# Feed-forward norms of a two-layer backbone: the squares added by VectorE ahead of one ones matmul

### What is the reference?

```python
def rmsnorm(x, g):
    x = x.astype(jnp.float32)
    return x * lax.rsqrt(jnp.mean(x * x, axis=-1, keepdims=True) + EPS) * g

def layer(x, cond, s0_h, s0_r, pos, p):
    ...
    h = rmsnorm(x, p["norm_mix"]) * (1.0 + sc_m) + sh_m
    y, S_a, S_b = token_mixers(h, p, s0_h, s0_r, pos)
    x = x + g_m * y
    h = rmsnorm(x, p["norm_ffn"]) * (1.0 + sc_f) + sh_f
    gate, up = jnp.split(h @ p["w_up"], 2, axis=-1)
    x = x + g_f * ((jax.nn.silu(gate) * up) @ p["w_down"])
    return x, S_a, S_b
```

### Which lines change?

For all norms but n1 the eight squares are added by VectorE: the first addition takes squares 0 and 1, the others the sum so far in f32 (`sqs`) and the next square; the last writes bf16 (`sq16`), and TensorE multiplies that once by the matrix of 1/1024. An addition is placed one residual after its square's, the seventh behind the last residual. The buffer of a square comes free with its addition (`nsa`) where before it was the matmul (`nmm`). The single matmul stands where the eighth stood.

```diff
     def norm(key):
         for kc in range(KC):
             C.add("nsd" if vector_square(key, kc) else "nsq", (key, kc))
-            C.add("nmm", (key, kc))
+            if key[0] == "n1":
+                C.add("nmm", (key, kc))
+            elif kc > 0:
+                C.add("nsa", (key, kc))
+        if key[0] != "n1":
+            C.add("nmm", (key, KC - 1))
...
+        def squares_taken(key, kc):
+
+            n = sq_n[(key, kc)]
+            if key[0] == "n1":
+                return [("nmm", n - 3)] if n >= 4 else []
+            if n < 2 or squares[n - 2][0][0] == "n1":
+                return []
+            k, c = squares[n - 2]
+            return [("nsa", C("nsa", (k, max(c, 1))))]
...
             def square_sum(key, kc):
-                if kc == 0 and key in prev_norm:
+                if kc == (0 if key[0] == "n1" else KC - 1) and key in prev_norm:
                     pw.wait_ge(s["nrs"], C("nrs", prev_norm[key]))
...
+                if key[0] != "n1":
+                    if kc == KC - 1:
+                        pw.wait_ge(s["nsa"], C("nsa", (key, kc)))
+                        pe.matmul(pj[3 + side[key]][:, :], lhsT=ones1024[:, :], rhs=sq16[side[key]],
+                                  start=True, stop=True).then_inc(s["nmm"], 1)
+                    return
...
+            def square_adds(key, kc):
+
+                if kc == 0:
+                    return
+                vw.wait_ge(s["nsq"], C("nsq", (key, kc)))
+                if kc > 1:
+                    vw.wait_ge(s["nsa"], C("nsa", (key, kc - 1)))
+                elif key in prev_sum:
+                    vw.wait_ge(s["nsa"], C("nsa", (prev_sum[key], KC - 1)))
+                if kc == KC - 1 and key in prev_norm and prev_norm[key][0] != "n1":
+                    vw.wait_ge(s["nmm"], C("nmm", (prev_norm[key], KC - 1)))
+                ve.tensor_tensor(out=sq16[side[key]] if kc == KC - 1 else sqs, in0=square_of(key, 0) if kc == 1 else sqs,
+                                 in1=square_of(key, kc), op=ALU.add).then_inc(s["nsa"], 1)
...
                         for f in range(KC):
                             residual(("out", l, i, f), l, c, 2)
+                            if f > 0:
+                                square_adds(("n2", l, i), f - 1)
+                        square_adds(("n2", l, i), KC - 1)
...
                             residual(("dn", l, i, f), l, c, 5)
+                            if f > 0:
+                                square_adds(("nn", l, i), f - 1)
...
+                        square_adds(("nn", l, i), KC - 1)
```

More of the change, by code:

```diff
@@ L768, in build_program @@
         sqn = [KT[2][:, :, :].rearrange("p a b -> p (a b)"), sb("sqn_s", [128, TB], BF16)[:, :]]
+        sqs = sb("sqs_s", [128, TB], F32)[:, :]
+        sq16 = [sb("sq16_%d_s" % i, [128, TB], BF16)[:, :] for i in range(2)]
         sqn1 = [sqh[:, :], sqn[1], och[:, :], KT[3][:, :, :].rearrange("p a b -> p (a b)")]
@@ L832, in square_of @@
             return sqn1[n % 4] if key[0] == "n1" else sqn[n % 2]
-        def square_free(key, kc):
-            return sq_n[(key, kc)] - (3 if key[0] == "n1" else 1)
+        def squares_taken(key, kc):
[6 more added lines that the diff above has]
+            return [("nsa", C("nsa", (k, max(c, 1))))]
         def modcol(l, c, comp, kc):
@@ L944, in build_program @@
         roped = [k[1] for k in C.of if k[0].startswith("rope_in")]
-        squares = [k[1] for k in C.of if k[0] == "nmm"]
+        squares = [(k, kc) for k in [k[1] for k in C.of if k[0] == "nrs"] for kc in range(KC)]
         applied = [k[1] for k in C.of if k[0] == "nt"]
@@ L954, in build_program @@
             prev_norm.update(before([k for k in norms if side[k] == sd]))
+        prev_sum = before([k for k in norms if k[0] != "n1"])
         def norm_block(key):
@@ L999, in square_sum @@
             def square_sum(key, kc):
-                if kc == 0 and key in prev_norm:
+                if kc == (0 if key[0] == "n1" else KC - 1) and key in prev_norm:
                     pw.wait_ge(s["nrs"], C("nrs", prev_norm[key]))
-                if kc == 0 and key[0] == "n2" and key[2] == 0:
+                if kc == KC - 1 and key[0] == "n2" and key[2] == 0:
                     for p in last_wide[key[1]]:
@@ L1438, in square @@
             def square(key, kc):
-                if square_free(key, kc) > 0:
-                    aw.wait_ge(s["nmm"], square_free(key, kc))
+                for name, value in squares_taken(key, kc):
+                    aw.wait_ge(s[name], value)
                 if key[0] == "n1":
@@ L1990, in vector_squares @@
             def vector_squares(key, kc):
-                if square_free(key, kc) > 0:
-                    vw.wait_ge(s["nmm"], square_free(key, kc))
+                for name, value in squares_taken(key, kc):
+                    vw.wait_ge(s[name], value)
                 xk = "x_in%d" % x_buffer(-1, key[2])
```

### Where does the old version spend its time?

One profiled execution on the slowest core, in us unless ns is written; L12 is line 12 of the kernel. 1 busy time (PEld: TensorE's weight loads), 2 busy tenths in 40 slices (PEclk: granted clock), 3 DMA queues, 4 the chain that ended last, 5 costly groups with the idle time before them and its releaser, 6 DMA issues.

```text
span 2629.4 us, 48250 instructions; the slowest of 8 cores (2605.5 to 2629.4 us)
## 1 busy us (share of the span) xinstructions
PE 2268.2 (86%) x15722; PEld 1187.7 (45%) x15992; DVE 1310.4 (50%) x2588; ACT 1284.7 (49%) x2112; POOL 833.8 (32%) x938
## 2 busy tenths in 40 slices
PE   2468787878699999999996979787869999999997
PEld 1245455545344444444444545454534444444443
DVE  3577878788313222222227788787842222222222
ACT  5757677677424323232327676868752322222221
POOL 0357868686200000000006786868630000000000
PEclk9689999999799999999998999999989999999999
DMA  8576555844465656564527647485146564656453
GB/s 251 122 122 102 114 98 96 134 95 91 139 210 160 213 159 214 160 196 144 184 89 127 118 85 134 74 136 95 47 149 212 160 212 160 215 159 184 144 184 120
DMA packets 139219, 381.79 MB, mean 145 GB/s; under 512 B 12576, under 2 KB 34592, under 8 KB 136544
## 3 DMA queue, kind: packets, MB, share of 16 engines
q1 hardware_dynamic: 111040, 299.25, 36.5%
q0 software_dynamic: 27936, 79.44, 19.6%
HBM read 421.64 MB, written 74.45 MB: 189 GB/s over the span
## 4 chain that ended last, share of the span: by engine, by line
PE 62%; ACT 10%; issue 9%; DVE 9%; DMA 6%; POOL 2%; DVEq 0%; SPq 0%; ACTq 0%; another core or an unknown queue 0%; POOLq 0%
PE pj L989 55%; DVE u_s L2080 3%; DMA rr_s<-xT 2%; PE pj L1025 2%; DMA rh_s<-ada_w 1%; PE pj L1009 1%; ACT hT_s L1480 1%; DMA o_cat<-och_s 1%; ACT rh_s L1639 1%; POOL sgg_s L2781 1%; PE pO L1139 1%; DVE och_s L2161 1%; DVE am_s L2488 1%; PE pO L1128 1%; DVE rh_s L2147 1%
## 5 line engine op out<-in xcount | busy, mean ns | idle before, releaser
L989 PE MATMUL pj<-hT_s,rh_s 128*128 128x512 bf16 x3448 | 766.0, 381 | 19.6 <-ACT hT_s L1480 11.5
L989 PEld LDWEIGHTS pj<-hT_s,rh_s 128*128 128x128 bf16 x3520 | 345.3, 98 | 435.7 <-issue 26.6
L2582 DVE TENSOR_TENSOR rh_s<-pj,u_s 128x512 bf16<-128x512 f32 x220 | 152.2, 692 | 579.8 <-PE pj L989 495.9
L989 PE MATMUL pj<-rh_s 128*128 128x512 bf16 x1725 | 390.4, 379 | 3.7 <-DVE rh_s L2582 1.9
L1938 ACT ACTIVATE u_s<-pj 128x512 f32<-128x512 f32 x220 | 130.7, 594 | 462.8 <-PE pj L989 462.6
L989 PEld LDWEIGHTS pj<-rh_s 128*128 128x128 bf16 x1760 | 171.6, 98 | 209.2 <-issue 2.8
L2080 DVE SCALAR_TENSOR_TENSOR u_s<-u_s,g_s,pP 128x128 f32<-128x128 f32 x624 | 213.7, 342 | 58.1 <-PE pP L1066 13.7
L989 PE MATMUL pj<-hT_s,hw_s 128*128 128x512 bf16 x922 | 219.1, 384 | 16.2 <-ACT sqh_s L1450 7.9
L2502 DVE SCALAR_TENSOR_TENSOR rr_s<-pj,small_s,rr_s 128x512 f32<-128x512 f32 x96 | 72.1, 751 | 213.1 <-PE pj L989 207.7
L989 PE MATMUL pj<-hT_s,gw_s 128*128 128x512 bf16 x633 | 155.9, 389 | 5.2 <-DVE rh_s L2178 2.2
L989 PE MATMUL pj<-hT_s,rr_s 128*128 128x512 bf16 x570 | 145.2, 400 | 12.7 <-ACT rh_s L1521 4.0
(11 more groups left out here) (185 smaller groups left out, 3586.9 us busy)
## 6 DMA issues: line engine op xcount, KB each, us to landing
rh_s<-w_up_b SPq DMA_DIRECT2D x220, 512.0 KB, 4.3
rh_s<-w_down_b SPq DMA_DIRECT2D x80, 704.0 KB, 4.0
w_up_b<-w_up POOLq DMA_DIRECT2D x44, 512.0 KB, 7.0
tn_s<-ada_w POOLq DMA_DIRECT2D x80, 256.0 KB, 5.5
rh_s<-w_out_b SPq DMA_DIRECT2D x40, 512.0 KB, 4.5
rr_s<-xT SPq DMA_DIRECT2D x8, 2048.0 KB, 13.5
ro_s<-rope SPq DMA_DIRECT2D x32, 512.0 KB, 6.4
w_down_b<-w_down POOLq DMA_DIRECT2D x16, 704.0 KB, 8.8
```

The costliest lines, as they stand in the source:

```text
L989: i = pe.matmul(po[:, :], lhsT=w[:, kc, :], rhs=src[:, kc, :], start=(kc == 0), stop=(kc == nk - 1))
L2582: ve.tensor_tensor(out=act[:, j, :], in0=pu[:, :], in1=gate[j % 2], op=ALU.mult).then_inc(s["pj_dve"], 1)
```

### How fast was the old version?

| | |
|---|---|
| time, median of 3 runs | 2640.69 us (2636.97 to 2642.11) |
| profiled execution, span of the slowest core | 2629.4 us |
| TensorE (PE) busy | 2268.2 us, 86% |
| VectorE (DVE) busy | 1310.4 us, 50% |
| ScalarE (ACT) busy | 1284.7 us, 49% |
| 900 to 1300 us, feed-forward of layer 0 | PE 394.91, DVE 113.82, ACT 123.72 us busy of 400; granted clock 1.00; DMA share 0.58 |

### Did it help?

The kernel now needs 1.5% less time.

| | before | after |
|---|---|---|
| time of the slowest core, runs kept | 2636.97, 2640.69, 2642.11 and 2653.55 us | 2602.34 and 2606.87 us |
| ratio, 95% interval | | 0.9854 (0.9808 to 0.9899) |
| profiled execution, slowest core | 2629.4 us | 2605.8 us |
| weight loads of TensorE | 15992 | 15852 |
| VectorE busy | 1310.4 us | 1396.5 us |

The kernel is 1.46% faster, 38.6 us of 2640.7, and the interval of that is 27 to 51 us. The ratio takes in a fourth run before, of 2653.55 us, which lies above the others. Seventeen further runs of the kernel before, made beside the experiments, lie between 2633.02 and 2646.36 us with a mean of 2640.0 us; against these the mean of the two runs after, 2604.6 us, is 35.4 us or 1.34% less.

A forecast was written before the change was run, and what follows sets the result against it. TensorE was taken to bound the feed-forward stretch, busy 394.9 of 400 us. From 2640.7 us, minus 30.2 (matmuls) and 8.3 (waits), plus 3.2 (exposed norms), came 2605.4; predicted 2606 us, range 2599 to 2619.

The forecast's parts named there:

- The two gains: In the feed-forward parts: 140 fewer TensorE matmuls, 30.2 us, and eight waits for a square gone, 8.3 us.
- 140 matmuls at 0.216 us, 30.2 us: TensorE's feed-forward stream: 20 norms lose seven matmuls each, at 0.216 us apiece, saving 30.2 us.
- Eight waits for the first square of nn: Eight down projections: TensorE stops for a square because ScalarE is behind; these waits vanish, saving 8.3 us.
- The 140 additions stay off the path: VectorE takes 140 additions of about 0.69 us, keeps up in output projections, and the sum's matmul behind others doesn't wait.
- almost no room: Output projection: VectorE needs 1.56 us for residual, addition and gaps in a TensorE step of 1.72 us.
- the strongest counter-case: VectorE falls behind in output projections; TensorE waits 2.1 us at each of 20 norms, giving about 2645 us.
- Four norms with nothing before them: First n2 and last nn of each layer: each shows one more addition and hand-over, 0.8 us, costing 3.2 us.
- The sum: Whole kernel: 2640.7 less 30.2 and 8.3, plus 3.2, gives 2605.4 us.

### Why was the prediction right?

Predicted were 2606 us and a likely range of 2599 to 2619; measured was a ratio of 0.9854, or 2602 us, and the two runs took 2602.34 and 2606.87 us. The two gains were right in mechanism and size; three readings on the way were not, and they are named below. The main cause of the gain is that TensorE, the engine that the feed-forward parts wait for, has 140 matmuls fewer in an unbroken stream, 0.216 us each. With seven matmuls per norm put back on data that was always ready, and VectorE's additions kept, the kernel took 0.9978 of the time before instead of 0.9854, and layer 1's feed-forward part 672.2 instead of 657.6 us.

- **140 matmuls at 0.216 us, 30.2 us.** Right. Putting them back cost 13.0 and 14.6 us in the two feed-forward parts, 27.6 us together, and 29.4 us in the whole time (mean 2634.0 us against 2604.6). Three of the 70 matmuls of a layer lie outside these stretches or where TensorE waits anyway, so 29 us were to be expected of the two; layer 1 has its 14.5 us, and layer 0, where the cores differ by 6 to 8 us, is 1.5 us short. The size had to be taken from the distance between starts (nine matmuls in 1.94 us), not from the 0.38 us that the row shows for one: at 0.38 us the sum would have been 53 us.
- **Where that price comes from.** In this trace a matmul of 512 columns, each with a weight load of its own, costs 0.216 us of the stream at full granted clock. The Trainium skill, page "TensorE: Matmul & The Clock Gate", section "Back-to-back issue gap", gives N / 2.4 + 2.5 ns, 216 ns for 512 columns, for a single gap, and 131 ns for a stream of weight loads and matmuls. The first is what this trace shows; by the second the 140 would be worth an estimated 18 us, and the measured 27.6 us decide against it here.
- **Eight waits for the first square of nn (the norm behind a down projection), 8.3 us.** Right, and the step most easily overlooked: the change also took away places at which TensorE had to be in step with ScalarE. It stopped about 1.05 us in each of eight down projections, because ScalarE was at a table load, the root and two shifts of the next block's norm. The prediction called the awaited square one of a later block; it is the first of nn, the norm of the very block whose down projection is running, and what held ScalarE was the later block's n2, the norm behind its output projection. With the kernel before left as it was and only that matmul moved one projection later, the time was 0.9957 (0.9942 to 0.9972) of before, and the two feed-forward parts 4.4 and 4.3 us shorter, 8.7 us.
- **The 140 additions stay off the path.** Right in effect, with the margin mis-sized. The prediction took 1.56 us of VectorE for a residual and an addition in a step of 1.72 us, "almost no room"; the trace after shows 0.38 us idle in a step of 1.73 us, so 1.35 us. What failed is the working of the 1.56 us: durations and gaps of 0.06 us were added, where the records of neighbouring instructions overlap (the addition starts 0.67 us after a residual shown with 0.75). There is a second margin that the strongest counter-case left out: with 120 more additions VectorE needed 1.86 us a step, more than TensorE's 1.73, and the time was still 0.9866 of before. VectorE ended such a projection 1.34 us behind TensorE, and the timeline of TensorE shows no stop; that the three banks and the long down projection behind it absorb the lag is the reading of this, and how much they could absorb stays open.
- **Four norms with nothing before them, 0.8 us each, 3.2 us.** There are three, and each costs slightly more. The last nn of layer 0 has 24 matmuls of the next layer before its sum, and TensorE doesn't wait for it; in the whole kernel after it waits for three sums. At the first n2 of each layer the time from the last residual to the sum's matmul grew from 1.62 to 2.49 us, by 0.87 us. (TensorE's wait grew more, from 1.3 to 2.6 us, as two of the matmuls taken away had stood in that time.) At the end of the kernel it was 1.0 us, from 14.7 to 15.7. Together that is 2.7 us. One norm too many and a price too low partly made up for each other, which is luck of half a microsecond.
- **The sum.** The feed-forward parts and the end give 16.9 + 18.7 - 1.0 = 34.6 us; predicted were 30.2 + 8.3 - 3.2 = 35.3 us. The 38.6 us of the ratio hold both within their interval of 27 to 51 us, and one high run of the kernel before, 2653.55 us, accounts for most of the difference: against seventeen later runs of it the gain is 35.4 us. The profiled executions don't show that total by themselves, as their means over the cores differ by 25.1 us only: the stretches ahead of the first residual and between the layers were 6.7 and 3.0 us longer after, and both scatter by 4 to 22 us over the cores.

### What carries over to other kernels?

Where one engine runs without a gap, price each of its instructions at the distance between starts, and count every instruction that another engine with idle time can take over. A small accumulating matmul between large ones can cost twice: by its place in the stream, and, in eight norms of this kernel, as a point at which TensorE must be in step with whoever makes its operand; look at the waits of those small ones first, as moving one of them in each of these eight norms gained 0.4% here. Before loading the other engine, find the shortest step in which both take part, read what it needs there from distances between starts too, and see whether banks and the next stage can take up a lag.

### What was not expected of the hardware?

VectorE's instructions overlap in the records: two f32 additions of 128x512 that follow each other start 0.60 us apart (809.66 and 810.26 us in the kernel with doubled additions), though each is shown with 0.68 to 0.69 us, and a residual of 0.74 us is followed after 0.66 us. A full stream of three such instructions took 1.86 us and not the 2.11 us of their durations. The Trainium skill, page "VectorE: DVE Perf Modes", section "The TRN2 errata — SBUF-src ops pay a fixed extra latency per instruction", gives (N + 151) / 0.96 ns for an f32 tensor_tensor, 691 ns for 512 columns; the trace has 692 ns where the output is bf16, and where it is f32 the measured 681 ns decide. Its section "The DRAIN you can't avoid" says that a following instruction starts before the pipeline is empty if it isn't held (made to wait for all earlier ones), and the 0.60 us, less than the 0.68 us shown for the first, agree with that.
